# Forgetting attention: pairs of projection tiles multiplied as 2x2 blocks, with seven block products in place of eight

### Which function is being tuned?

```python
def odd_layer(x, norm_g, w_in, b_forget, w_out):
    hn = rmsnorm(x, norm_g)
    proj = hn @ w_in                              # 2048 -> 4 * 2048 + 16
    q, k, v, z, f_logit = jnp.split(proj, cuts, axis=-1)
    log_f = jax.nn.log_sigmoid((f_logit + b_forget).astype(jnp.float32))
    o = forgetting_attention(q.reshape(shp), k.reshape(shp), v.reshape(shp), log_f)
    o = o * jax.nn.silu(z)
    return x + o @ w_out
```

### What was edited?

In the attention stage the four tiles that head u + 1 needs (q, k, v, z) are taken as two pairs: (q, k) and (v, z). A pair is a 2x2 block product: the weights in blocks of 1024 rows by one tile of 128 columns ("11", "12", "21", "22"), the activations in blocks of 1024 features by 256 tokens. The Winograd form of Strassen's method needs seven block products of 1024 x 128 x 256 instead of eight, with sums of blocks as operands:

- **Activations.** Four sums (S1 to S4) of blocks are made once (`fold_whole`, `fold_sums` on DVE, `fold_round` on ACT, `fold_gpsimd` on POOL), in two halves q = 0 and 1 of four k-tiles each. S3 takes the place of a block of `act_hi` and `act_lo` (`fold_last_round`, `fold_last_rest`), behind the first half of tile `N_ODD + 3`.
- **Weights.** Per pair DVE makes four sums in place (T1 to T4, 128x1024 each) and two rests (l1, l2); ACT casts seven operands; POOL makes the five other rests, two instructions each. SP loads the four blocks of a pair into four buffers whose roles swap from pair to pair (`w7_sync`).
- **Outputs.** Both banks hold partial sums in their first 256 columns. Per pair ACT copies out x1, x5, x2 and c21, DVE adds c12, c22 and c11 (128x256 each).
- **PE.** `w7_product`: 8 k-tiles times three matmuls of 128x256, 24 per product. The order in a unit is now s, product 0 of pair 0, vt, products 1 to 3, tp, products 4 to 6, pv, the seven products of pair 1. Pair 0 gives q and k, pair 1 gives v and z of the next head.
- **The mixed heads** 0 to 14 go to DRAM and come back before the output projection, since the sums lie in `mix`.
- **The weight stream** of SP is no longer one loop: the tiles of heads 1 to 15 lie behind all others and are fetched by `w7_sync`.

The core of the diff (PE's, ACT's and DVE's part):

```diff
+        def w7_product(pe, u, par, pp, i):
+            p = at_pair(u, pp)
+            b, d = w7_banks(pp)
+            dst = (b, d, b, d, b, d, b)[i]
+            slot = w7_slot(par, pp, i)
+            if i in (1, 2):
+                w7_prep.wait(pe, f"l{i}", p)
+            else:
+                pe.wait_ge(w7_lo, p * 5 + (W7_POOL.index(i) + 1))
...
+            hi, lo = w7_acts[i]
+            first = i in (0, 1, 5)
+            for j in range(HK):
+                pe.matmul(dst, w_hi[:, slot, j, :], hi[:, j, :], start=first and j == 0, stop=False,
+                          skip_group_check=True)
+                pe.matmul(dst, w_lo[:, slot, j, :], hi[:, j, :], start=False, stop=False, skip_group_check=True)
+                mm = pe.matmul(dst, w_hi[:, slot, j, :], lo[:, j, :], start=False, stop=j == HK - 1,
+                               skip_group_check=True)
+            mm.then_inc(w7_pe, 1)
...
+                fill(0, 0)
+                turn(u)
+                fill(0, 1, 2, 3)
+                early(0, 8)
+                V.wait(pe, "sc3", u)
...
+                S.mark(mm, "tp")
+                fill(0, 4, 5, 6)
+                early(8, 10)
+                V.wait(pe, "pl", u)
...
+                S.mark(mm, "pv")
+                fill(1, *range(7))
...
+                cast(0, 2)
+                cast(0, 3)
+                out(0, "x1")
+                values(u)
+                cast(0, 4)
+                out(0, "x5")
+                cast(0, 5)
+                exps(u)
+                load_decay(u + 1)
+                out(0, "x2")
+                cast(0, 6)
+                cast(1, 0)
+                turned(u)
...
+            def last_unit(u):
+                A.start(u)
+                for i in range(4):
+                    act.wait_ge(w7_pe, 7 * W7_PAIRS - (1, 0, 3, 2)[i])
+                    cast(act, 2 * N_OUT3 + i, i)
+                values(u)
+                exps(u)
...
+                prepare(u, par, 0, "T2")
+                decayed(u)
+                prepare(u, par, 0, "T3")
+                prepare(u, par, 0, "l2")
+                largest(u)
+                prepare(u, par, 0, "T4")
+                scaled(u)
...
         def forget_scalar(act):
...
             act.dma_start(decays, at_cum[0:ODD_HEADS, :]).then_inc(decay_stored, 16)
+            fold_round(act, 0)
+            taken(act, N_ODD + 1, (N_ODD + 1) % 2,
+                  lambda: nc.scalar.activation(at_k_in, ps[:, (N_ODD + 1) % 2, :], ACT.Copy))
+            fold_round(act, 1)
```

More of the change, by code:

```diff
@@ L43 @@
 N_ODD = N_F + 1
[L44 removed]
+N_OUT3 = N_ODD + 4
 N_TILES = N_OUT3 + KT
+W7_UNITS = ODD_HEADS - 1
+W7_PAIRS = 2 * W7_UNITS
+W7_RING = 4
 NEG = -1.0e30
@@ L308, in meet @@
             eng.wait_ge(met, 3 * k)
[L311 to L344, removed]
         def gemm(pe, n, par, free=None, act_ready=None, halves=(0, 1), outputs=1, turned=0):
@@ L1872, in build_program @@
         at_const = sem("at_const")
+        at_first = sem("at_first")
+        mixed_stored = sem("mixed_stored")
+        mix_loaded = [sem(f"mix_loaded{j}") for j in range(len(MIX_PARTS))]
         bias_loaded = [sem("bias_loaded0"), sem("bias_loaded1")]
[L1875 to L1896, removed]
+        od_pe = Steps(sem("od_pe"), "s vt tp pv")
+        od_act = Steps(sem("od_act"), "vn e0 e1 e2 e3 pt gs")
+        od_dve = Steps(sem("od_dve"), "dc0 dc1 dc2 dc3 diag mx0 mx1 mx2 mx3 vl rec sc0 sc1 sc2 sc3 pl mix qh qc kh kc")
@@ new lines, in in_twos, with attention_tensor, turn, unit @@
+        def in_twos(eng, unit):
+            unit(0, 0)
+            with eng.Fori(0, (W7_UNITS - 1) // 2) as two:
+                for j in (1, 2):
+                    unit(two * 2 + j, j % 2)
+        def attention_tensor(pe):
+            A, V, S = od_act, od_dve, od_pe
+            def turn(u):
+                if isinstance(u, int) and u == 0:
+                    pe.wait_ge(evac_act, N_ODD + 3 - ODD_SHIFT)
+                else:
+                    w7_out.wait(pe, "c11", at_pair(u, -1))
+                    w7_part.wait(pe, "c21", at_pair(u, -1))
+                for b in range(TB):
+                    mm = pe.transpose(ps[:, 7, b * P:(b + 1) * P], at_v_in[:, b * P:(b + 1) * P], ident[:])
+                S.mark(mm, "vt")
+            def unit(u, par, more=True):
@@ L1944, in unit @@
-                fill(2)
-                fill(3)
+                            pe.wait_ge(evac_act, N_OUT3 - ODD_SHIFT)
+                        gemm_two(pe, N_OUT3, 2, k0=k0, k1=k1)
+                if isinstance(u, int) and u == 0:
+                    pe.wait_ge(at_first, 4)
+                else:
+                    V.wait(pe, "kc", u - 1)
+                for b in range(TB):
+                    for i, (q, k) in enumerate(((at_q, at_k), (at_q_lo, at_k), (at_q, at_k_lo))):
+                        mm = pe.matmul(ps[:, 2 + b, 0:(b + 1) * P], q[:, b * P:(b + 1) * P],
+                                       k[:, 0:(b + 1) * P], start=i == 0, stop=i == 2)
@@ L1994, in unit, with attention_scalar, load_decay, values @@
+            for j in range(2, 4):
+                gemm(pe, N_ODD + j, (N_ODD + j) % 2, free=(evac_act, N_ODD + j - 1 - ODD_SHIFT))
+            in_twos(pe, unit)
+            unit(ODD_HEADS - 1, 1, False)
+        def attention_scalar(act):
+            A, V, S = od_act, od_dve, od_pe
+            def load_decay(u):
+                act.dma_start(at_decay, decays[bass.ds(u, 1), :].broadcast_to([P, T])).then_inc(decay_loaded, 16)
+            def values(u):
                 S.wait(act, "vt", u)
```

642 lines of the change are left out of this document (474 added, 168 removed).

### What does the profiler show before the change?

The page is one execution under the profiler, slowest core; times in us unless marked ns, Lnnn a source line. Parts: engine busy times, 40 slices in busy tenths (PEclk is TensorE's granted clock), DMA queues, the critical chain, the costliest instruction groups (busy, mean ns, idle before and its releaser), DMA issues.

```text
span 2983.8 us, 47371 instructions
## 1 busy us (share of the span) xinstructions
PE 2930.7 (98%) x18318; PEld 2361.9 (79%) x18318; DVE 1230.7 (41%) x1811; ACT 1185.7 (40%) x1604; POOL 1275.3 (43%) x973
## 2 busy tenths in 40 slices
PE   8999999999999999999999999999999999999998
PEld 6777777777777887777787777887888888888887
DVE  7565555334434128777823343123222222222312
ACT  6433444255655223333334563234333233333422
POOL 1223332433334546766643334444444444444543
PEclk9999999999999999999999999999999999999999
DMA  5111111322223443233342233433322232322343
GB/s 217 59 59 59 58 53 58 92 80 78 70 71 97 156 127 103 88 100 99 95 141 85 92 106 121 148 119 100 95 91 92 88 91 89 97 88 91 96 127 115
DMA packets 94390, 290.17 MB, mean 97 GB/s; under 512 B 10288, under 2 KB 16560, under 8 KB 93248
## 3 DMA queue, kind: packets, MB, share of 16 engines
q1 hardware_dynamic: 69440, 242.19, 26.1%
q10 hardware_dynamic: 24832, 46.28, 4.7%
HBM read 269.52 MB, written 18.91 MB: 97 GB/s over the span
## 4 chain that ended last, share of the span: by engine, by line
PE 82%; DVE 9%; issue 5%; POOL 2%; ACT 1%; DMA 1%; DVEq 0%; ACTq 0%; POOLq 0%; SPq 0%
PE ps L366 16%; PE ps L368 16%; PE ps L367 16%; PE ps L1056 4%; PE ps L1057 4%; PE ps L1058 4%; PE ps L1376 3%; PE ps L1378 2%; PE ps L1377 2%; DVE arena L2798 1%; POOL w_lo L2939 1%; PE ps L1441 1%; PE ps L1108 1%; PE ps L1921 1%; PE ps L1938 1%
## 5 line engine op out<-in xcount | busy, mean ns | idle before, releaser
L2939 POOL TENSOR_TENSOR w_lo<-raw,w_hi 128x512 fp32r<-128x512 f32 x872 | 1156.9, 1349 | 1655.5 <-ACT w_hi L789 1654.4
L366 PE MATMUL ps<-act_hi,w_hi 128*128 128x512 f32 x2192 | 860.7, 393 | 9.8 <-POOL w_lo L2939 4.4
L368 PE MATMUL ps<-act_lo,w_hi 128*128 128x512 f32 x2192 | 853.9, 390 | 0.0
L367 PE MATMUL ps<-act_hi,w_lo 128*128 128x512 f32 x2192 | 853.3, 389 | 0.0
L789 ACT ACTIVATE w_hi<-raw 128x1024 fp32r<-128x1024 f32 x440 | 464.2, 1055 | 582.0 <-PE ps L368 350.2
L366 PEld LDWEIGHTS ps<-act_hi,w_hi 128*128 128x128 f32 x2192 | 411.5, 188 | 107.6 <-issue 14.7
L368 PEld LDWEIGHTS ps<-act_lo,w_hi 128*128 128x128 f32 x2192 | 411.4, 188 | 86.3
L367 PEld LDWEIGHTS ps<-act_hi,w_lo 128*128 128x128 f32 x2192 | 411.7, 188 | 84.3 <-issue 0.7
L1056 PE MATMUL ps<-act_hi,w_hi 128*128 128x512 f32 x736 | 294.4, 400 | 0.0
L1057 PE MATMUL ps<-act_hi,w_lo 128*128 128x512 f32 x736 | 287.0, 390 | 0.0
L1058 PE MATMUL ps<-act_lo,w_hi 128*128 128x512 f32 x736 | 286.7, 390 | 0.0
(11 more groups left out here) (439 smaller groups left out, 3530.8 us busy)
## 6 DMA issues: line engine op xcount, KB each, us to landing
raw<-stream SPq DMA_DIRECT2D x440, 512.0 KB, 3.5
residual<-mix ACTq DMA_DIRECT2D x32, 256.0 KB, 2.1
arena<-residual ACTq DMA_DIRECT2D x32, 256.0 KB, 2.7
arena<-x_rows SPq DMA_DIRECT2D x4, 1024.0 KB, 18.2
arena<-x ACTq DMA_DIRECT2D x16, 256.0 KB, 2.9
kept_qk<-mix ACTq DMA_DIRECT2D x16, 256.0 KB, 2.3
arena<-kept_qk ACTq DMA_DIRECT2D x16, 256.0 KB, 3.7
arena<-decays ACTq DMA_DIRECT2D x16, 256.0 KB, 3.1
```

Of the source, the lines that this page charges most:

```text
L366: pe.matmul(dst, w_hi[:, slot, j, :], act_hi[:, a, :], start=first, stop=False)
L367: pe.matmul(dst, w_lo[:, slot, j, :], act_hi[:, a, :], start=False, stop=False)
L368: mm = pe.matmul(dst, w_hi[:, slot, j, :], act_lo[:, a, :], start=False, stop=last)
L2939: last = nc.gpsimd.tensor_tensor(w_lo[:, s, part, :], raw[:, s % 2, part, :], w_hi[:, s, part, :].bitcast(F32), ALU.subtract)
```

### How long did it take before?

| | |
|---|---|
| median of three runs | 2986.66 us |
| the three runs | 2986.60, 2986.66, 2988.08 us |
| span of the profiled execution, first to last instruction | 2983.8 us |
| PE busy | 2930.7 us, 98% of the span |
| DVE, ACT, POOL busy | 1230.7, 1185.7, 1275.3 us |
| mean granted TensorE clock | 0.996 |

### What was expected?

PE alone was taken to bound the attention stage. -48.0 + 13.5 + 29.6 + 1.6 + 10.7 = +7.4 us on 2986.66 gave 2994 us, range 2978 to 3012.

### Did it help?

Run time went up by 0.84%.

The change makes the kernel slower: 3011.32 us (median of 4 runs, 3010.94 to 3013.08) against 2986.63 (4 runs, 2985.85 to 2988.08). The ratio is 1.0084, 95% interval 1.0070 to 1.0098. The profiled execution has a span of 3009.4 us, 25.6 above that of before.

The account below looks back on a forecast made before the run.

Parts of the forecast that it names:

- a late l2: Rival: DVE comes late with l2 in every unit, adding 10 to 28 us, around 3008; chance 0.12.
- The gain, -48.0: Attention stage: seven products of narrow matmuls at 0.1200 us save 1.60 us per pair, over 30 pairs.
- The half price of the last rival: Rival: in the stage a narrow matmul costs half a wide one, 33 us more gain, 2961; chance 0.03.
- The wait ahead of tp, +13.5: In each of 15 units PE waits 0.9 us ahead of tp, range 0.7 to 1.1.
- the last term "3.69 us": Chain ahead of tp: first exponential to the end of the scaling takes 3.69 us, part of 6.6 us.
- l2 in time by 0.6 us: In each unit l2 is ready at about 7.6 us, PE reaches product 2 at 8.2; costed at nothing.
- The start, +29.6: Layer's start: first logits matmul can start at 2081.1, where unit 0 began at 2051.51; between 27 and 33.
- The wait for tile `N_ODD + 3`: Layer's start: PE waits about 10.8 us for this tile, whose casts stand behind three roundings of the sums.
- The clock, +1.6 ahead of unit 0: After some 17 us idle, PE comes back slower once, ahead of unit 0, costing 1.6 us.
- The rival in which it falls in each unit: Rival: 0.9 us idle lowers the clock in each unit, losing 1.6 us each, 3018; chance 0.05.
- The last unit, +10.7: Ahead of the first output tile PE waits 9.1 us, plus 1.6 for the clock; bounds 8 to 12.
- From the span to the median, 2.86: The measured median was taken to lie 2.86 us above the profiled execution's span.

Follow-up runs that it names:

- e4: Kernel before, with each 128x512 projection matmul of units 0 to 14 written as two of 128x256: 3021.01 us beside 2987.62.
- e10: e1 with v's low part behind the scaling, q's and k's roundings on ACT, and a one-column exponential ahead of x5: 2998.91 us.
- e12: e10 with e9's order (second last rest between T1 and l1), and POOL's first-pair operand 5 rest waiting for DVE's scaling: 2979.69 us.
- e1: Changed kernel, with the cast of operand 5 moved behind the exponentials on ACT: 2992.87 us.
- e2: Changed kernel, with POOL's rests of operands 5 and 6 of the first pair done for 8 of 128 columns only: 2992.02 us.
- e5: e1 with a one-column exponential ahead of x5 on ACT and the first pair's T4 behind the scaling on DVE: 3007.59 us.
- e3: Changed kernel, with k's copy and the two casts of tile N_ODD+3 ahead of all roundings of the sums on ACT: 3011.92 us.
- e6: Changed kernel, with the first pair's operand 0 cast and rest ahead of the second half of the sums' roundings and low parts: 3011.77 us.
- e7: Changed kernel with the moves of e3 and e6 together: 3010.76 us.
- e9: e1 with one last rest, then q's and k's low parts ahead of T1 and l1 at the layer's start, other rest behind l2: 2994.32 us.

### Why was the prediction right, and where it was off?

The forecast of 2994 us had the sign, and the result, 3011.3, lies in its range of 2978 to 3012, at the very end. That it does is in part luck: the forecast's own terms with their bounds gave 2986 to 3002, and the range was stretched to 3012 for a late l2, which is not what happened. It missed by 17 us. Its steps:

- **The gain, -48.0.** Right. The pace of 0.1200 us holds in the unit and in e4 (0.2267 to 2 x 0.1198), and the shortest unit of e10 and of e12 takes 45.66 us, 0.1 below 45.75. In the changed kernel a unit without its idle time takes 47.93 - 1.90 = 46.03, 0.28 more than forecast: not quite 4 us of the miss over the 15 units. The starts say where it goes. Across the wait ahead of tp they lie 2.18 us apart where the pace is 0.12, so the wait costs 2.06 us and not 1.90; and 0.1 to 0.2 us go at product 2 (see l2). The half price of the last rival is out.
- **The wait ahead of tp, +13.5: the step that failed.** The mechanism, its place and its chain were right (e1). The size was not: 27.5 us. The forecast gave the last term "3.69 us" with the scaling at 1.28, and let the meeting with a rest of POOL cost 0.2 us as the upper bound. It costs 1.47 (e2). The text had the law two paragraphs further down, from the earlier trace rows, and drew it on instructions with two SBUF inputs only. That is 14 of the 17 us.
- **l2 in time by 0.6 us.** Too much: the margin is nothing. The forecast had l2 ready 7.6 us behind the first logits matmul. Here it ends 8.1 us behind it, since l2 met POOL and took 2.31 us in place of 1.22, and product 2 is due at that moment. Its first matmul comes 0.14 us behind the end of l2 and 0.26 behind the last of product 1, where the pace is 0.12:

```profile
2420.98 2.31 DVE L2119 TENSOR_TENSOR w_lo<-raw,w_hi 128x1024 fp32r<-128x1024 f32 x1
...
2423.17 0.28 PE L2039 MATMUL ps<-mix_r,w_hi 128*128 128x256 f32 x1
2423.43 0.38 PE L2036 MATMUL ps<-mix_r,w_hi 128*128 128x256 f32 x1
```

The waits view lists no such wait in the changed kernel, 0.2 us a unit in e1, 1.9 in e5.

- **The start, +29.6.** Measured 27.1, and 1.5 less again because the v tile began earlier, for which no run gives the cause. The forecast counted from the transposes at 2051.51 to the first logits; by that count the 29.6 were 26.2, just below its bounds of 27 to 33. The wait for tile `N_ODD + 3` was 8.2 us and not 10.8. The forecast timed DVE's sums from the trace of before, where DVE's memset, which the trace puts behind a load of constants, begins 2.6 us behind the v tile; here it begins 0.5 us behind it:

```profile
2032.27 0.48 DVE L2353 MEMSET arena<- 16x512 f32 x1 [4.45 <-DMA arena<-consts]
...
2028.69 0.48 DVE L2698 MEMSET arena<- 16x512 f32 x1 [2.34 <-DMA at_cmask<-consts]
```

The first row is of the kernel before. The wait ahead of unit 0 was 17.5, forecast 17. What the forecast did not say, and e3, e6 and e7 showed: POOL's work put into a gap makes DVE's instructions there longer, and none of these orders starts unit 0 earlier by more than a microsecond. e9's 4.9 us were lost again inside unit 0.

- **The clock, +1.6 ahead of unit 0.** About right: the first logits took 3.89 us in place of 1.92. The rival in which it falls in each unit is out, but not wholly: it fell in two of the other units, of 49.5 and 49.4 us in place of 47.9, which is 3 us of the miss. Two windows of 10 us in them:

```profile
2140.00:2150.00 10.00, 7.92 (x55) 0.83 0.31 113
2570.00:2580.00 10.00, 8.10 (x56) 0.83 0.51 175
```

- **The last unit, +10.7.** Measured 11.9, with a wait of 9.6 us for 9.1. Another 0.4 is vt, which now stands behind the logits, where this count begins. No experiment touched it.
- **From the span to the median, 2.86.** Here it is 1.9 us (3011.3 against a span of 3009.4).

Together: +14.0 for the wait ahead of tp, +3.6 for what goes behind it and at product 2, +3 and +0.4 for the clock, +1.2 for the last unit, -2.5 and -1.5 for the start, -0.9 for the median. That is the 17 us.

The forecast cited half of a rule. The Trainium skill, SBUF — State Buffer, section SBUF: two separate sides, names two kinds of DVE instructions that exclude GpSimd's: those with two SBUF inputs, and those in a 2-port perf mode. The scaling has one SBUF input and writes SBUF, and e2 shows it held up (2.75 us with, 1.28 without the rests). This fits the second kind: from 128 to 512 columns the scaling takes 0.29 to 0.48 us alone (e12), 0.5 ns a column, where a DVE sum with two inputs takes 1.2 (1.22 us for 1024). That it runs in such a mode no row names. The forecast named the first alone and said that it gave "no other sum here"; with the second, a turn of 1.27 us belonged on the scaling.

What stays open: why the clock fell behind a wait of 1.9 to 2.1 us in some units and not in others. The runs show only that it did: in 2 of 14 such units of the changed kernel, and in none of e5, where PE waits 1.9 us in the mean ahead of product 2 in 14 units. It also stays open how much of e5's loss is T4's.

### What carries over to other kernels?

A chain that is timed from the trace of before holds its durations only while its neighbours stay. When a change gives POOL work that lies beside a DVE instruction on the critical chain, price that instruction as if it waited for one of POOL's (here 1.27 us), and look which of the two starts first. If the other engine has slack, a semaphore that makes it wait can be worth as much as the best reordering: here one wait on POOL gave 17.7 us, 0.6% of the kernel, and moving the cast (e1) 18.4. And a product saved is only worth its count times the pace of the form it needs: with halves of 128x256 a saving of 12.5% in columns became 7% in time.

### What did the runs show of the hardware?

- A DVE instruction with one SBUF input is held up by POOL as well: the 128x512 scaling takes 0.48 us alone (e12) and 1.43 in the mean beside rests; the copy of 128x512 (`L2414`) 0.42 us alone and 1.48 beside a rest (e9). The mask, from PSUM to PSUM, took 0.70 us and the maxima from PSUM 1.67 us beside POOL's rests, and 0.70 and 1.68 in the kernel before.
- What is added fits turns of whole instructions better than a shared rate. The four small scalings together take 1.28 us alone; beside the same rests they took 2.36 when POOL began 0.8 us behind them, 4.40 when it began 0.2 us behind (e10), and once 5.38 (e9), while one of POOL's instructions takes 1.27.
- PE's wait of 1.9 to 2.1 us was followed by a stretch at half clock in 2 of 14 units of the changed kernel and in none of 14 in e5. In e1, whose waits are 0.5 us, none follows.
